# Two attentions of eight heads run as one pipeline of sixteen, with another order within a step

## The edit

The loops of both attentions are joined in every engine's program. Step t of the joined loop does the stick-breaking links of step t and the sliding-window links of step t - 8. The temporaries of the sliding heads move from `at[2..3]` to `at[4..5]`, and the waits between the two kinds become waits for single heads. Within a step, TensorE does the weighted values ahead of the triangular sums; ACT makes the high part of the weights behind Abs and ahead of the high part of the softplus, and the output evictions last; DVE does the output remainders a step later, at the start of a step, and the sliding links ahead of the stick-breaking ones. The later attention of sixteen heads calls the same functions, with the other temporaries.

```diff
@@ TensorE
-            sb_scores(0)
-            for t in range(NH + 3):
-                if t % 2 == 0 and t + 2 < NH:
-                    sb_scores(t // 2 + 1)
-                if 1 <= t <= NH:
-                    sb_sums(t - 1)
-                if t >= 3:
-                    h = t - 3
-                    weighted(h, h, [w_[:, h % 2, :] for w_ in (wph, wpl)], h, g("w_lo"), h + 1, g("sb_pv_done"))
...
+                elif base == 0:
+                    pe.wait_ge(g("sb_d"), NH - 1 + n)
...
-                    ins = pe.transpose(tb[:, (c + 1) % 3 * P:((c + 1) % 3 + 1) * P], at[2 + n % 2][:, c * P:(c + 1) * P], ident)
+                    ins = pe.transpose(tb[:, (c + 1) % 3 * P:((c + 1) % 3 + 1) * P], at[4 + n % 2][:, c * P:(c + 1) * P], ident)
...
-            pe.wait_ge(g("zm_done"), NH)
-            sm_scores(0, 0, [win_parts(h) for h in (0, 1)])
-            for t in range(NH + 2):
+            sb_scores(0)
+            for t in range(2 * NH + 2):
+                u = t - NH
                 if t % 2 == 0 and t + 2 < NH:
-                    sm_scores(t // 2 + 1, 0, [win_parts(h) for h in (t + 2, t + 3)])
+                    sb_scores(t // 2 + 1)
+                elif t % 2 == 0 and u + 2 < NH:
+                    if u + 2 == 0:
+                        pe.wait_ge(g("qk_lo"), 12)
+                        pe.wait_ge(g("kb_lo"), 1)
+                    sm_scores(u // 2 + 1, 0, [win_parts(h) for h in (u + 2, u + 3)])
+                if 0 <= t - 3 < NH:
+                    h = t - 3
+                    weighted(h, h, [w_[:, h % 2, :] for w_ in (wph, wpl)], h, g("w_lo"), h + 1, g("sb_pv_done"))
                 if 1 <= t <= NH:
-                    if t == 1:
-                        pe.wait_ge(g("sb_d"), NH)
-                    turn(t - 1, 0)
-                if t >= 2:
-                    h = t - 2
+                    sb_sums(t - 1)
+                if 1 <= u <= NH:
+                    turn(u - 1, 0)
+                if u >= 2:
+                    h = u - 2
@@ ACT, stick_step(t)
-                if t >= 4 and t % 2:
-                    o_hi((t - 4) // 2)
+                if 0 <= h < NH:
+                    act.wait_ge(g("w_done"), h + 1)
+                    if h >= 2:
+                        act.wait_ge(g("sb_pv_done"), h - 1)
+                    act.copy(wph[:, h % 2, P:A4], at[h % 4]).then_inc(g("wph_done"), 1)
                 if 1 <= t <= NH:
...
                     act.activation(l_, l_, ACT.Exp, scale=-1.0).then_inc(g("l_step"), 1)
-                if 0 <= h < NH:
-                    act.wait_ge(g("w_done"), h + 1)
-                    if h >= 2:
-                        act.wait_ge(g("sb_pv_done"), h - 1)
-                    act.copy(wph[:, h % 2, P:A4], at[h % 4]).then_inc(g("wph_done"), 1)
-                if t < NH:
                     act.wait_ge(g("l_step"), 3 * t + 2)
                     act.activation(l_, l_, ACT.Ln, bias=1.0).then_inc(g("l_step"), 1)
+                if t >= 4 and t % 2:
+                    o_hi((t - 4) // 2)
@@ ACT, the joined loop
+            for t in range(2 * NH + 4):
+                if t < NH + 4:
+                    stick_step(t)
+                if t >= NH:
+                    softmax_step(t - NH, 0, NH, wph)
@@ DVE, stick_step(t) loses its o_lo
-                if t >= 4 and t % 2:
-                    o_lo((t - 4) // 2)
@@ DVE, the joined loop
+            for t in range(2 * NH + 4):
+                if t == NH:
+                    v.wait_ge(g("bias_landed"), 16)
+                if 6 <= t <= NH + 4 and t % 2 == 0:
+                    o_lo((t - 6) // 2)
+                if t >= NH:
+                    softmax_step(t - NH, 0, NH, wph, wpl)
+                if t < NH + 3:
+                    stick_step(t)
```

More of the change, by code:

```diff
@@ L840, in sm_scores @@
                     pe.wait_ge(g("t_done"), 2 * (base + 2 * (i - 1)))
-                elif i == 1 and base > 0:
+                elif base == 0:
+                    pe.wait_ge(g("zm_done"), NH - 2 + 2 * i)
+                elif i == 1:
                     pe.wait_ge(g("kn_in"), KT)
@@ L858, in win_parts @@
                 return [(two(QB + T * (h // 2), po, po + HD), two(KBD + T * (h // 4), po, po + HD))]
-            pe.wait_ge(g("qk_lo"), 12)
-            pe.wait_ge(g("kb_lo"), 1)
-            pe.wait_ge(g("zm_done"), NH)
-            sm_scores(0, 0, [win_parts(h) for h in (0, 1)])
-            for t in range(NH + 2):
-                if t % 2 == 0 and t + 2 < NH:
-                    sm_scores(t // 2 + 1, 0, [win_parts(h) for h in (t + 2, t + 3)])
-                if 1 <= t <= NH:
-                    if t == 1:
-                        pe.wait_ge(g("sb_d"), NH)
-                    turn(t - 1, 0)
-                if t >= 2:
-                    h = t - 2
+            sb_scores(0)
+            for t in range(2 * NH + 2):
+                u = t - NH
+                if t % 2 == 0 and t + 2 < NH:
+                    sb_scores(t // 2 + 1)
[7 more added lines that the diff above has]
+                    weighted(h, h, [w_[:, h % 2, :] for w_ in (wph, wpl)], h, g("w_lo"), h + 1, g("sb_pv_done"))
+                if 1 <= t <= NH:
+                    sb_sums(t - 1)
[3 more added lines that the diff above has]
+                    h = u - 2
                     vs = NH + 2 * (h // 4) + h % 2
@@ L1312, in _, with stick_step @@
             act.preload_act_table_set("natural_log_exp_and_others")
-            for t in range(NH + 4):
+            def stick_step(t):
                 h, l_ = t - 3, at[4 + t % 2]
@@ L1344, in _ @@
                     act.copy(arh[:, KBD:KBD + 2 * T], un[:, 2560:2560 + 2 * T]).then_inc(g("kb_hi"), 1)
[L1347 to L1371, removed]
@@ L1373, in _, with softmax_step @@
-            softmax_steps(0, NH, wph)
+            def softmax_step(t, base, heads, part):
+                if 2 <= t <= heads + 1:
+                    n = t - 2
+                    act.wait_ge(g("turned"), base + n + 1)
+                    if n >= 2:
+                        act.wait_ge(g("sm_pv_done"), base + n - 1)
+                    elif base == 0:
+                        act.wait_ge(g("sb_pv_done"), NH - 1 + n)
+                    else:
+                        act.wait_ge(prod, ev("ukv", 15))
+                    act.copy(part[:, n % 2, P:A4], bank[(6, 0)[n % 2]][:, 0:A3]).then_inc(g("pt_hi"), 1)
+                if t < heads:
+                    act.wait_ge(g("negm_done"), base + t + 1)
+                    if t >= 2:
+                        act.wait_ge(g("turned"), base + t - 1)
+                    elif base == 0:
+                        act.wait_ge(g("sp_lo"), NH - 1 + t)
+                    for b, c0, c1 in ((0, 0, P), (1, P, A3)):
+                        act.activation(at[4 + t % 2][:, c0:c1], at[t % 2][:, c0:c1], ACT.Exp,
+                                       bias=st[:, t % 2, 2 + b:3 + b],
+                                       accum_out=st[:, t % 2, 4 + b:5 + b]).then_inc(g("exp_done"), 1)
+                    if base == 0:
+                        act.activation(st[:, t % 2, 6:8], st[:, t % 2, 2:4], ACT.Exp,
+                                       bias=sinkb[:, t:t + 1]).then_inc(g("exp_done"), 1)
+                if t >= 4 and t % 2 == 0:
+                    o_hi((base + NH + t - 4) // 2)
@@ L1423, in _ @@
                     values(6 + 2 * s + b, b, bank[(t0 + 4 * s + 2 + b) % 4], 4 * s, ev("ukv", 4 * s + 2 + b))
-            softmax_steps(NH, MH, wph1)
+            for t in range(MH + 4):
+                softmax_step(t, NH, MH, wph1)
             act.preload_act_table_set("silu_and_others")
@@ L1912, in _ @@
                                     arh[:, KBD:KBD + 2 * T].bitcast(F32), ALU.subtract).then_inc(g("kb_lo"), 1)
[L1915 to L1935, removed]
-                        if base == 0:
[L1937 to L1940, removed]
-                        v.wait_ge(own, tick())
[L1942 to L1951, removed]
@@ L1953, in _, with softmax_step @@
-            v.wait_ge(g("bias_landed"), 16)
-            softmax_steps(0, NH, wph, wpl)
+            def softmax_step(t, base, heads, part, part_lo):
+                if t < heads:
+                    v.wait_ge(g("scores_done"), base + t + 1)
+                    if base == 0 and t < 2:
+                        v.wait_ge(g("w_lo"), NH - 3 + t)
+                    s_ = st[:, t % 2, :]
+                    for b, c0, c1 in ((0, 0, P), (1, P, A3)):
+                        if base == 0:
+                            bias, first = biasw[:, t, b * P + P - 1::-1], sinkb[:, t:t + 1]
+                        else:
+                            bias, first = con[:, C_MLA + (1 - b) * P:C_MLA + T], -3.0e38
+                        z = score_banks(t // 2)[t % 2][:, T * b:T * b + c1 - c0]
+                        v.tensor_tensor_reduce(at[t % 2][:, c0:c1], z, bias, 1.0, first,
+                                               ALU.add, ALU.max, s_[:, b:b + 1]).then_inc(g("t_done"), 1)
```

(26 more changed lines are left out.)

## The computation

```python
def stick_breaking_attention(q, k, v):
    ...
        z = jnp.einsum('bhqd,bshd->bhqs', q_blk, k, preferred_element_type=F32) * scale
        ...
        causal = key_pos[None, :] < q_pos[:, None]
        log_beta = jax.nn.log_sigmoid(z)
        log_1m_beta = jnp.where(causal, jax.nn.log_sigmoid(-z), 0.0)
        between = lax.cumsum(log_1m_beta, axis=3, reverse=True) - log_1m_beta
        w = jnp.where(causal, jnp.exp(log_beta + between), 0.0)
        return jnp.einsum('bhqs,bshd->bqhd', w.astype(v.dtype), v)
    ...

def sliding_window_attention(q, k, v, sinks, rel_bias_table):
    ...
    logits = jnp.einsum('bnqkgd,bnskd->bnkgqs', qb, kb, preferred_element_type=F32) * d ** -0.5
    ...
    logits = jnp.where(valid[None, :, None, None], logits + bias, -jnp.inf)
    sink = sinks.astype(F32).reshape(Hkv, G)[:, :, None, None]
    m = jnp.maximum(jnp.max(logits, axis=-1, keepdims=True), sink)
    p = jnp.exp(logits - m)
    p = p / (jnp.sum(p, axis=-1, keepdims=True) + jnp.exp(sink - m))
    out = jnp.einsum('bnkgqs,bnskd->bnqkgd', p.astype(v.dtype), vb)
    return out.reshape(B_, S, Hq * d)

def even_mixer(h, w_in, sinks, rel_bias_table, w_out):
    ...
    return jnp.concatenate([o_a, o_b], axis=-1) @ w_out
```

## The kernel as it stood

| | us |
|---|---|
| median of three runs | 1022.23 (1021.93 to 1024.06) |
| profiled execution | 1024.74, span 1022.4 |
| TensorE, DVE, ACT busy in the span | 946.6, 673.4, 511.8 |
| stick-breaking, first to last masking | 418.7 to 442.2 |
| first sliding-window row reduction | 458.4 |
| last sliding-window row reduction | 474.4 |

### Its profile

One profiled execution on the slowest core, in us unless ns is written; L12 is line 12 of the kernel. 1 busy time (PEld: TensorE's weight loads), 2 busy tenths in 40 slices (PEclk: granted clock), 3 DMA queues, 4 the chain that ended last, 5 costly groups with the idle time before them and its releaser, 6 DMA issues. The chain is left out here.

```text
span 1022.4 us, 20304 instructions
## 1 busy us (share of the span) xinstructions
PE 946.6 (93%) x7615; PEld 926.1 (91%) x7615; DVE 673.4 (66%) x1298; ACT 511.8 (50%) x951; POOL 59.4 (6%) x53
## 2 busy tenths in 40 slices
PE   6999879999999899658999999999789999999997
PEld 5999879999999799657999999999677999999997
DVE  4999465676665556656757666556889657666552
ACT  4662364554444355646544454445377535454443
POOL 1058101000000010000000000000000000000000
PEclk9999789999999899778999999999979999999999
DMA  8333433766656456200646665665330346666661
GB/s 231 115 114 103 124 104 114 201 188 191 184 170 192 124 156 195 73 1 1 186 144 193 198 185 172 191 193 145 100 102 2 107 142 200 191 184 174 184 185 54
DMA packets 275318, 148.56 MB, mean 145 GB/s; under 512 B 5961, under 2 KB 273210, under 8 KB 275258
## 3 DMA queue, kind: packets, MB, share of 16 engines
q1 hardware_dynamic: 274330, 146.02, 49.6%
q0 software_dynamic: 608, 1.52, 0.5%
q10 hardware_dynamic: 320, 0.20, 0.1%
HBM read 146.39 MB, written 1.06 MB: 144 GB/s over the span
## 5 line engine op out<-in xcount | busy, mean ns | idle before, releaser
L460 PE MATMUL bank<-x0h,whi 128*128 128x256 f32 (+1 forms) x1080 | 310.8, 288 | 10.1 <-DVE x0l L1477 4.8
L461 PE MATMUL bank<-x0l,whi 128*128 128x256 f32 (+1 forms) x1080 | 308.7, 286 | 0.0
L462 PE MATMUL bank<-x0h,wlo 128*128 128x256 f32 (+1 forms) x1080 | 308.4, 286 | 0.0
L1453 DVE TENSOR_TENSOR wlo<-raw,whi 128x1024 fp32r<-128x1024 f32 (+3 forms) x184 | 204.2, 1121 | 90.2 <-ACT whi L1061 89.9
L460 PEld LDWEIGHTS bank<-x0h,whi 128*128 128x128 f32 x1080 | 208.2, 193 | 12.9 <-ACT sq L1075 5.1
L1061 ACT CAST whi<-raw 128x1024 fp32r<-128x1024 f32 (+3 forms) x184 | 174.9, 961 | 81.3 <-PE bank L462 81.2
L462 PEld LDWEIGHTS bank<-x0h,wlo 128*128 128x128 f32 x1080 | 208.2, 193 | 0.0
L461 PEld LDWEIGHTS bank<-x0l,whi 128*128 128x128 f32 x1080 | 207.2, 192 | 0.0
L1581 DVE TENSOR_TENSOR wlo<-raw,whi 128x1024 fp32r<-128x1024 f32 x108 | 132.1, 1223 | 65.3 <-ACT whi L1143 64.5
L460 PE MATMUL bank<-x1h,whi 128*128 128x256 f32 x532 | 155.0, 291 | 16.4 <-DVE un L2032 6.1
L461 PE MATMUL bank<-x1l,whi 128*128 128x256 f32 x532 | 152.8, 287 | 0.0
(11 more groups left out here) (241 smaller groups left out, 1292.0 us busy)
## 6 DMA issues: line engine op xcount, KB each, us to landing
raw<-in_ffn_w_gate SPq DMA_DIRECT2D x44, 512.0 KB, 4.0
raw<-in_ffn_w_up SPq DMA_DIRECT2D x44, 512.0 KB, 4.1
raw<-in_ffn_w_down SPq DMA_DIRECT2D x32, 448.0 KB, 4.4
raw<-in_w_gate SPq DMA_DIRECT2D x22, 512.0 KB, 4.0
raw<-in_w_up SPq DMA_DIRECT2D x22, 512.0 KB, 4.2
raw<-in_w_in SPq DMA_DIRECT2D x20, 512.0 KB, 3.9
raw<-in_even_w_in SPq DMA_DIRECT2D x18, 512.0 KB, 4.6
raw<-in_ffn_w_down SPq DMA_DIRECT2D x16, 512.0 KB, 4.5
```

The source lines that it names most:

```text
L460: pe.matmul(o, w[0], x[0], start=first, stop=False, skip_group_check=True)
L461: pe.matmul(o, w[0], x[1], start=False, stop=False, skip_group_check=True)
L462: return pe.matmul(o, w[1], x[0], start=False, stop=last, skip_group_check=True)
L1453: ins = v.tensor_tensor(l_, x, h_.bitcast(F32), ALU.subtract)
```

## On the chip

Faster: a run takes 1.2% less time than it did.

The changed kernel takes 1009.33 us (median of 4 runs, 1008.48 to 1011.11) where the kernel before takes 1022.85 us (4 runs, 1021.93 to 1024.06). The ratio is 0.988, 95% interval 0.9864 to 0.9896. The profiled execution took 1009.5 us, with a span of 1007.5 us.

A forecast was written before the change was run, and what follows sets the result against it. No engine is full where the change acts; handoffs between engines hold the steps. The terms 3 + 13 - 4.5 give about 11.5 us, less about 1 us for waits: 1012 us, 80% range 1007 to 1017.

The forecast's parts named there:

- The periods: Seven stick-breaking periods: weight copy behind Abs reaches DVE about 0.8 us sooner; 3.36 us falls to 2.9-3.0, about 3 us back.
- The seam: Last masking to first sliding-window row reduction: 16.20 us falls to about 3.2 us in one pipeline, 13 us saved.
- The drain that moves into the first sliding steps: Stick-breaking heads drain in the first three sliding steps: 2.3 us each becomes about 3.7, 4 to 5 us come back.
- the mixed chain: Mixed steps become a serial chain of 6 to 7 us at TensorE clock 0.68 or lower: about 1026 us; slower 0.04.
- TensorE's clock: Stick-breaking periods: weighted sum ahead of the triangular one, at a low clock, takes back part of about 3 us.
- Nothing else moves: Rest of the kernel: DMA stands still here, weight slots are already filled, so the saving goes through to the end.
- The 1 us that the forecast took off for engines that meet each other's waits: Joined loops: in-order engines meeting each other's waits cost about 1 us of the saving.

## Review

### Why the prediction was right, and which of its terms were not

The prediction said 1012 us, and the kernel takes 1009.33 us. The direction and the size hold; the account behind them holds in part. Below, the stretch is the time from the first masking of stick-breaking scores to the last output remainder of the sliding heads, the part that the change reorders; a period is the time from one masking to the next, the seam that from the last masking to the first row reduction of a sliding head.

**Main cause.** Inside a stick-breaking step, two operations of ACT stood in the wrong place of an in-order queue. The copy of the weights' high part, for which DVE waits, stood behind two operations of other heads; and the eviction of finished outputs, for which nobody waits soon, stood ahead of both and made ACT wait for TensorE (1.78, 0.75, 3.66 and 2.64 us before the four evictions of the stick-breaking heads). From the trace of the kernel before, with the two maskings (L1890) that bound the longest period:

```profile
433.01 0.55 DVE L1890 TENSOR_TENSOR un<-bank,con 128x384 f32<-128x384 f32 x1
433.48 0.55 DVE L1894 SCALAR_TENSOR_TENSOR un<-un 128x384 f32<-128x384 f32 x1
...
435.90 0.37 ACT L1310 CAST x1h<-bank 128x256 fp32r<-128x256 f32 x1 [1.78 <-PE bank L462]
436.16 0.51 ACT L1330 CAST x0h<-un 128x384 fp32r<-128x384 f32 x1
...
438.81 0.55 DVE L1890 TENSOR_TENSOR un<-bank,con 128x384 f32<-128x384 f32 x1
...
444.04 0.37 ACT L1310 CAST x1h<-bank 128x256 fp32r<-128x256 f32 x1 [0.75 <-PE bank L462]
...
452.54 0.37 ACT L1310 CAST x1h<-bank 128x256 fp32r<-128x256 f32 x1 [3.66 <-PE bank L462]
...
456.94 0.37 ACT L1310 CAST x1h<-bank 128x256 fp32r<-128x256 f32 x1 [2.64 <-PE bank L462]
```

DVE had the softplus (L1894) ready at 434.03 us; its copy on ACT (L1330), queued behind the eviction, started at 436.16 us.

With both moved, TensorE's weighted values ahead of its sums, and the two attentions still apart, the stretch from the first masking to the last output remainder fell from 61.79 to 51.81 us, 9.98 of the 13.84 us that the whole change gains in the trace; timed, 5.9 to 11.9 us. Either of the two moves alone gave 6.91 us (the copy) and 6.01 us (the evictions) in its trace. TensorE's order alone was not tried in the kernel before; undone in the changed kernel, it made no difference that could be resolved. Joining the two loops adds the other 3.9 us. Joining alone, with the old order, gains 4.18 us in the trace and 3.8 to 10.2 us timed. The timed intervals of the two parts overlap, so that the order is the larger part rests on the traces.

The Trainium skill says the same of the queues ("PSUM — Partial Sum Buffer", section "Engine vs sequencer instructions": ScalarE's and VectorE's queues are strictly first in, first out). This trace agrees: in the 1.78 us before the first eviction ACT did nothing, and the other heads' links came after it.

**The periods, forecast to give 3 us: 4.57 us.** The loop was read rightly: Abs, three operations of ACT, then the remainder on DVE. With the copy behind Abs, the periods of 3.36 us went to between 2.48 and 2.80 us (2.9 to 3.0 were forecast, but six operations at 0.43 us and an eviction of 0.37 us in every second step add up to 2.77). The forecast gave this to all seven, and only four got shorter. The first two maskings stand 0.5 us apart, and the next two periods (3.4 and 3.74 us), in which the pipeline fills, stayed as they were. The three plain ones gave 2.31 us. The other 2.26 us came from one period of 5.80 us, now 3.54 us, which the prediction missed: it held the first eviction, and the mean of 3.36 us hid it behind the short first one. With only the evictions moved it fell to 3.71 us. It is still the longest of the last four, because DVE's output remainder, at the start of a step, now waits for the late eviction ahead of the masking:

```profile
433.39 0.35 ACT L1310 CAST x1h<-bank 128x256 fp32r<-128x256 f32 x1
...
433.77 0.42 DVE L1886 TENSOR_TENSOR x1l<-bank,x1h 128x256 fp32r<-128x256 f32 x1 [0.33 <-ACT x1h L1310]
434.11 0.55 DVE L1897 TENSOR_TENSOR un<-bank,con 128x384 f32<-128x384 f32 x1
```

A mean over periods should have been opened into its periods.

**The seam, forecast to give 13 us by joining: 12.54 us, but not by joining alone.** The prediction took the 16.2 us between the two attentions as a fixed cost of their being apart. With the loops apart and the new order it was 11.33 us. So 4.95 us were the old order's and its clock's, and joining took off the next 7.59 us. It lengthened the sliding periods by 3.73 us (15.23 to 18.96 us), which leaves 3.86 us for joining, where the forecast gave it 13 less 4.5, 8.5 us.

**The drain that moves into the first sliding steps, forecast to take 4.5 us back: 3.26 us.** The three mixed periods take 2.74, 3.00 and 2.65 us where 3.7 us were forecast. DVE is busy for 8.46 of 8.70 us there, so little is left to gain with this work. That the term came near is partly luck: the forecast took 2.3 us for each of them before, again a mean, and they took 0.88, 2.19 and 2.19 us. Joined with the old order they take 3.36, 4.85 and 2.65 us, and the sliding periods take back 5.73 us. This is the mixed chain that the prediction named as the strongest way to the other side; it eats over half of the 10.27 us that the seam gives in that kernel, not all. The clock was 0.74 in these periods with the old order and 1.00 with the new, and what each of the two is worth there was not separated.

**TensorE's clock, forecast to take part back: it gave.** The forecast feared the low level. The granted clock went up instead, from 0.75 and 0.68 to 0.87 and 1.00, also with the loops apart. With the kernel before left as it is and 97 idle-time matmuls added, the clock was 0.97 and 1.00 and 3.70 us were gained in the trace (1.8 to 5.7 us timed), 2.72 us of them in the seam. So about 2.7 of the 4.95 us by which the new order shortens the seam can be the clock's, and about 1 us of the periods'; this is an estimate and no upper bound, since the added matmuls can also hold up real ones. The plain periods do not hang on the clock: with only the weight copy moved two of them took 2.48 us at a clock of 0.71. The Trainium skill ("TensorE: Matmul & The Clock Gate", section "Why this matters for your kernels") warns of idle gaps between bursts of matmuls, after which the clock is back at its low level; the traces agree in part. In the kernel before TensorE waited 2.73 us for DVE's remainder up to 422.68 us and 2.76 us up to 446.76 us, and the clock was 0.50 from 424 to 426 us and from 448 to 450 us. But a wait of 2.75 us up to 438.61 us had no fall behind it, and in the changed kernel the clock was 0.50 from 458 to 460 us with no wait over 1.35 us in the eight us before. Why the clock rose with the new order is left open.

**Nothing else moves: right.** From the end of the stretch to the end of the program pass 541.93 us before and 541.87 us after. The 1 us that the forecast took off for engines that meet each other's waits has no counterpart: the four parts of the stretch add up to the whole, 4.57 + 12.54 - 3.26 - 0.01 = 13.84 us.

Taken as stretches of time the terms came within 1.6 us each. Taken as causes they did not, and that the total still came out is luck: the prediction gave 3 us to the order and 8.5 us to the joining, and the traces give about 10 and 4.

### What to carry to other kernels

In a loop that interleaves several heads over in-order engines, put first in each step what another engine waits for, and last what only drains a result; do this before joining loops, since joining inherits every misplaced wait. When a gap between two stages looks like a fixed cost of their being apart, look in it for waits of the same kind as in the steady steps, and for the clock. A mean period hides the odd long one and the odd short one: list the starts.

### What was not expected of the hardware

A busy share does not tell the clock of the same stretch. In the kernel before, TensorE was busy 1.69 of 6.00 us at a granted clock of 1.00, and 2.84 of 6.00 us at 0.50, its low level (1.2 GHz), twelve microseconds earlier:

```profile
424.00:430.00 6.00, 2.84 (x17) 2.32 (x16) 4.13 (x9) 4.67 (x11) 0.00 (x0) 0.50 0.01 3
430.00:436.00 6.00, 5.86 (x36) 5.25 (x36) 3.73 (x8) 3.27 (x8) 0.00 (x0) 0.66 0.00 1
436.00:442.00 6.00, 1.69 (x12) 1.48 (x12) 3.53 (x8) 4.94 (x12) 0.00 (x0) 1.00 0.00 0
```

What came before differs: TensorE waited 2.73 us for a remainder until 1.3 us ahead of the first six, and was busy for 5.86 us of the six just ahead of the second. In the second six it waited 2.75 us too, and the clock stayed at 1.00. Matmuls that nothing reads, put into idle time, made an otherwise unchanged pipeline 1.8 to 5.7 us faster.
